# A decoder-layer kernel on eight cores: squares added on VectorE, another order around the pooling groups, a last pass in column pieces

**Profiler page.** The page is one execution under the profiler, slowest core; times in us unless marked ns, Lnnn a source line. Parts: engine busy times, 40 slices in busy tenths (PEclk is TensorE's granted clock), DMA queues, the critical chain, the costliest instruction groups (busy, mean ns, idle before and its releaser), DMA issues.

```text
span 7056.4 us, 112701 instructions; the slowest of 8 cores (7007.1 to 7056.4 us)
## 1 busy us (share of the span) xinstructions
PE 6852.2 (97%) x46880; PEld 4531.4 (64%) x46880; DVE 1696.2 (24%) x2977; ACT 861.9 (12%) x1384; POOL 313.3 (4%) x591
## 2 busy tenths in 40 slices
PE   8999988999999999999999999999999999999995
PEld 3655555666766666666666666666666666666663
DVE  2388600243321222212111111100111111100125
ACT  2410000233443000011000000000000000000001
POOL 0000000000000000000000000000000000000000
PEclk7899999999999999999999999999999999999997
DMA  4855666555556555677555555566655555566657
GB/s 120 204 144 145 174 163 163 137 114 138 127 123 129 115 108 111 125 152 153 117 111 117 113 112 112 130 138 142 126 114 116 112 114 112 127 139 143 124 133 173
DMA packets 201291, 929.69 MB, mean 132 GB/s; under 512 B 23552, under 2 KB 32416, under 8 KB 152544
## 3 DMA queue, kind: packets, MB, share of 16 engines
q0 software_dynamic: 86832, 482.42, 40.9%
q1 hardware_dynamic: 113968, 440.06, 19.6%
HBM read 1233.96 MB, written 259.24 MB: 212 GB/s over the span
## 4 chain that ended last, share of the span: by engine, by line
PE 92%; DMA 4%; DVE 2%; issue 1%; ACT 0%; SPq 0%; DVEq 0%; ACTq 0%
PE mb L563 89%; DMA r<-P_d 2%; PE sb L512 1%; DVE r L1186 1%; DVE r L1059 1%; PE tb L597 1%; PE ob L606 1%; PE sb L588 0%; DMA r<-x_oth 0%; DVE r L1053 0%; DMA r<-x_own 0%; PE tb L574 0%; DMA r<-kv_d 0%; DMA r<-x_row 0%; DVE r L1051 0%
## 5 line engine op out<-in xcount | busy, mean ns | idle before, releaser
L563 PE MATMUL mb<-r,r 128*128 128x384 bf16 (+3 forms) x44608 | 6654.6, 311 | 90.7 <-DMA r<-P_d 50.8
L563 PEld LDWEIGHTS mb<-r,r 128*128 128x128 bf16 x44608 | 4352.1, 98 | 2344.4 <-issue 153.5
L808 ACT ACTIVATE r<-r 128x384 f32<-128x384 f32 (+1 forms) x258 | 125.9, 489 | 3305.2 <-DVE r L1011 3305.2
L1011 DVE TENSOR_TENSOR r<-mb,r 128x384 f32<-128x384 f32 (+1 forms) x258 | 132.7, 515 | 1054.6 <-PE mb L563 1054.4
L1030 DVE TENSOR_TENSOR r<-mb,r 128x384 f32<-128x384 f32 (+1 forms) x288 | 145.1, 513 | 985.6 <-PE mb L563 977.9
L1019 DVE TENSOR_TENSOR r<-mb,r 128x384 bf16<-128x384 f32 (+1 forms) x258 | 132.8, 515 | 956.6 <-PE mb L563 956.6
L1205 POOL DMA_DIRECT2D r<-w_in x152 | 80.8, 532 | 2592.5 <-PE mb L563 2458.5
L1083 DVE SCALAR_TENSOR_TENSOR r<-r,sb 128x384 f32<-128x384 f32 (+1 forms) x224 | 111.2, 532 | 261.2 <-PE sb L588 252.2
L983 DVE TENSOR_TENSOR r<-mb,r 128x384 f32<-128x384 f32 (+1 forms) x96 | 49.2, 512 | 452.4 <-PE mb L563 450.7
L1059 DVE SCALAR_TENSOR_TENSOR r<-r,r 128x1016 bf16<-128x1016 bf16 x128 | 154.8, 1209 | 0.0
L1205 POOL DMA_DIRECT2D r<-w_down x160 | 84.8, 533 | 1206.6 <-PE mb L563 1196.9
(11 more groups left out here) (111 smaller groups left out, 1533.5 us busy)
## 6 DMA issues: line engine op xcount, KB each, us to landing
r<-w_in POOLq DMA_DIRECT2D x152, 1024.0 KB, 10.4
r<-w_gate POOLq DMA_DIRECT2D x86, 1024.0 KB, 10.0
r<-w_upf POOLq DMA_DIRECT2D x86, 1024.0 KB, 10.6
r<-w_down POOLq DMA_DIRECT2D x128, 608.0 KB, 10.5
xa_d<-r SPq DMA_DIRECT2D x96, 514.0 KB, 4.9
r<-xa_d SPq DMA_DIRECT2D x96, 514.0 KB, 11.8
ks<-ck SPq DMA_DIRECT2D x72, 512.0 KB, 4.2
vs<-cv SPq DMA_DIRECT2D x72, 512.0 KB, 4.2
```

What stands on the lines that cost most here:

```text
L563: ins = PEe.matmul(mb[g.gi % NMB][:, 0:g.n], lhsT=tile(kc), rhs=rhs(kc), start=(kc == 0), stop=(kc == g.nkc - 1))
L808: A.activation(out=sg_t[k % 4][:, 0:n], in_=sg_t[k % 4][:, 0:n], func=AF.Silu).then_inc(s_sl, 1)
L1011: TT(out=sg_t[k % 4][:, 0:n], in0=ps[:, 0:n], in1=rstdB[:, c0:c0 + n], op=ALU.mult).then_inc(s_evd, 1)
```

**Timings so far.**

| what | value |
|---|---|
| median of 3 runs | 7076.17 us (7048.0, 7076.17, 8187.27) |
| the profiled execution's own time | 7057.53 us |
| its span on the slowest core | 7056.4 us |
| spans of the 8 cores | 7007.1 to 7056.4 us |
| busy: TensorE, VectorE, ScalarE | 6852.2, 1696.2, 861.9 us |

**Reference program.**

```
h = rms_norm(x, norm_mix)                       # D = 4096
q, k, v, u, gates = split(h @ w_in)             # 3 x 3072, 2048, 2 x 4096
a  = dilated_attention(q, k, v) @ w_up_attn     # three head groups, window 128, 512, 2048
pb = (trailing_mean(u, w) - u) @ w_pool_map * pool_scale    # w = 2, 4, 8, 16: four pooling groups
x  = x + (sigmoid(gates[0]) * a + sigmoid(gates[1]) * pb) @ w_out
hf = rms_norm(x, norm_ffn)
x  = x + (silu(hf @ w_ffn_gate) * (hf @ w_ffn_up)) @ w_ffn_down     # 11008 = 86 x 128
y  = rms_norm(x, norm_final)
```

**Change tried.** At the start VectorE adds the squares of the eight chunks of a piece into one tile (accx), and TensorE sums that tile with 4 matmuls instead of summing each chunk with 4 as it comes; the chunks are also handled one group earlier. The projections in front of the four pooling groups are 4, 3, 3, 2 instead of 3, 2, 2, 2 (the total of projections is the same, so fewer are left for the attention part, and two more rows have their gates computed ahead, in PRE). The feed-forward passes are 39, 39 and 8 tiles. The down projection of the last pass (kind wz) goes through all 32 rows for one column piece after the other. Its weights are loaded into 32 tiles of their own (wk) during the gate and up projections of that pass, its residual lies in memory by pieces (xa0 to xa2) and is loaded four rows at a time (xz). The squares of a piece are added while it runs, and its rows are scaled and stored while the next piece runs. The gate results have three buffers instead of four.

```diff
-PASSES = ((0, 38), (38, 38), (76, 10))
+PASSES = ((0, 39), (39, 39), (78, 8))
 PWIN = (2, 4, 8, 16)
-PRE = [c for c in range(KC) if c % 8 < 4]
+PRE = [c for c in range(KC) if c % 8 < 4 + (c < 16)]
...
-    for pg, ahead in enumerate((3, 2, 2, 2)):
+    for pg, ahead in enumerate((4, 3, 3, 2)):
         for _ in range(ahead):
             qkv(*more.pop(0))
         for i in range(4):
...
-            c = had.pop(0)
-            ab(c)
-            order_ab.append(c)
+            for c in had[:1 + (len(had) > now[::-1].index(c) + 1)]:
+                ab(c)
+                order_ab.append(c)
+                had = had[1:]
...
+        if ti == len(PASSES) - 1:
+
+            for pi, (c0, n) in enumerate(OWN):
+                for c in range(KC):
+                    put(new(), pi, "wz", c, ti, c0, n, 0, nch)
+            break
         for c in range(KC):
             job = new()
             if nch > KC:
-                h = nch // 2
+                h = (nch + 1) // 2
                 ld = load(("w_down", c, 0, h, cc0))
-                load(("w_down", c, 0, h, cc0 + h))
+                load(("w_down", c, 0, nch - h, cc0 + h))
             else:
                 ld = load(("w_down", c, 0, nch, cc0))
             for pi, (c0, n) in enumerate(OWN):
...
 def events(groups):
-    ev = [("x", q) for q in range(8)] + [("r", 0)]
-    behind = {1: [("x", 8), ("x", 9)], 2: [("x", q) for q in (10, 11, 12)], 3: [("x", q) for q in (13, 14, 15)] + [("r", 1)],
-              4: [("x", 16), ("x", 17)], 5: [("x", q) for q in (18, 19, 20)], 6: [("x", q) for q in (21, 22, 23)] + [("r", 2)]}
+    ev = [("x", q) for q in range(8)] + [("r", 0)] + [("x", q) for q in (8, 9, 10)]
+    behind = {0: [("x", 11), ("x", 12)], 1: [("x", q) for q in (13, 14, 15)], 2: [("r", 1)],
+              3: [("x", q) for q in (16, 17, 18)], 4: [("x", 19), ("x", 20)], 5: [("x", q) for q in (21, 22, 23)], 6: [("r", 2)]}
     for c in range(32):
...
-    y_t = dout("y_t", [KC, 128, T])
+    y_p = [dout("y%d" % i, [8, 128, 4 * n]) for i, (_, n) in enumerate(OWN)]
...
+    xa_p = [dscr("xa%d" % i, [8, 128, 4 * n], F32) for i, (_, n) in enumerate(OWN)]
...
-    sqb = [R.tile([128, 4, 384], F32) for _ in range(3)]
+    sqb = [R.tile([128, 4, 384], F32) for _ in range(2)]; accx = R.tile([128, 4, 384], F32)
...
+    wk = [Region(FF + PASSES[-1][1] * T * 2 + 2048 * c, SB_HI).tile([128, 8, 128], BF16) for c in range(31)]
+    wk.append(R.tile([128, 8, 128], BF16))
+
+    xz_at = [Z0, Z0 + 6144] + [hT_lo + 6144 * i for i in range(10)] + [hT_lo + size([128, KC, T], BF16) + 6144 * i for i in range(4)]
+    xz = [Region(o, SB_HI).tile([128, 1536], F32) for o in xz_at]
...
+    def last_rows(p, c):
+
+        n = OWN[p][1]
+        t = (8 if p == 1 else 0) + c // 4
+        return t, xz[t][:, 0:4 * n].rearrange("p (r n) -> p r n", r=4)[:, c % 4, :]
+
+
+    scaled_at = lambda c: () if c < 4 else (c - 4,) if c < 28 else (2 * c - 32, 2 * c - 31)
...
-        def own_squares(q):
-            p = q // 8
+        def own_squares(p):
             n, bank = OWN[p][1], Sb[p % 2]
-            if q == 16:
+            if p == 2:
                 PEe.wait_ge(s_rt, 1)
-            PEe.wait_ge(s_sq, q + 1)
+            PEe.wait_ge(s_ad, 7 * (p + 1))
             for k in range(4):
-                ins = PEe.matmul(bank[:, 0:n], lhsT=ones_f[:, :], rhs=sqb[q % 3][:, k, 0:n], start=(q % 8 == 0 and k == 0),
-                                 stop=(q % 8 == 7 and k == 3))
+                ins = PEe.matmul(bank[:, 0:n], lhsT=ones_f[:, :], rhs=accx[:, k, 0:n], start=(k == 0), stop=(k == 3))
             ins.then_inc(s_nrm, 1)
...
         def group(g):
-            PEe.wait_ge(s_w[g.load % NSLOT], w_need[g.load])
-            slot = wslot[g.load % NSLOT]
+            if g.kind == "wz":
+                if g.pi == 0 and g.a % 8 == 0:
+                    PEe.wait_ge(s_wk[g.a // 8], 128)
+                slot = wk[g.a]
+            else:
+                PEe.wait_ge(s_w[g.load % NSLOT], w_need[g.load])
+                slot = wslot[g.load % NSLOT]
...
+        def last_sums(p):
+            c0, n = OWN[p]
+            PEe.wait_ge(s_az, 31 * (p + 1)); PEe.wait_ge(s_rr, 3)
+            PEe.matmul((Sb[0], Sb[1], Ob)[p][:, 0:n], lhsT=ones_f[:, :], rhs=acc[:, c0:c0 + n], start=True, stop=True).then_inc(s_rs, 1)
...
         for kind, i in EV:
-            if kind == "x":
+            if kind == "r":
                 own_squares(i)
...
-        rstd_sums(1)
+            if GR[i].kind == "wz" and GR[i].pi and GR[i].a == 1:
+                last_sums(GR[i].pi - 1)
+        last_sums(2)
...
         def own_squares(q):
             n = OWN[q // 8][1]
             A.wait_ge(s_x[q % NX], 16 * (q // NX + 1))
-            if q >= 3:
-                A.wait_ge(s_nrm, q - 2)
-            A.activation(out=sqb[q % 3][:, :, 0:n], in_=xb[q % NX][:, :, 0:n], func=AF.Square).then_inc(s_sq, 1)
+            if q % 8 == 0:
+                if q:
+                    A.wait_ge(s_nrm, q // 8)
+            elif q >= 3:
+                A.wait_ge(s_ad, (q - 2) - (q - 2) // 8)
+            A.activation(out=(sqb[q % 2] if q % 8 else accx)[:, :, 0:n], in_=xb[q % NX][:, :, 0:n], func=AF.Square).then_inc(s_sq, 1)
...
+            elif g.kind == "wz":
+                x = last_rows(g.pi, g.a)[1]
                 A.wait_ge(s_evd, evD[g.gi])
-                if g.a:
-                    A.wait_ge(s_acc, KC + g.a)
-                    A.activation(out=sq[:, :], in_=x2[g.a][:, :], func=AF.Square).then_inc(s_q2, 1)
+                if g.a == 0:
+                    if g.pi == 0:
+                        A.wait_ge(s_rs, 3); A.wait_ge(s_acc, KC)
+                    A.activation(out=acc[:, c0:c0 + n], in_=x, func=AF.Square).then_inc(s_qz, 1)
                 else:
-                    A.wait_ge(s_rs, 3)
-                    A.activation(out=acc[:, :], in_=x2[0][:, :], func=AF.Square).then_inc(s_acc, 1)
+                    if 31 * g.pi + max(0, g.a - 2):
+                        A.wait_ge(s_az, 31 * g.pi + max(0, g.a - 2))
+                    A.activation(out=sq[:, 512 * (g.a % 2):512 * (g.a % 2) + n], in_=x, func=AF.Square).then_inc(s_qz, 1)
+                if g.pi and g.a == 1:
+                    last_roots(g.pi - 1)
...
+        def last_roots(p):
+            c0, n = OWN[p]
+            A.wait_ge(s_rs, 4 + p); A.wait_ge(s_evd, evD[FIRST["wd"][-1] - 1])
+            A.activation(out=rstdB[:, c0:c0 + n], in_=(Sb[0], Sb[1], Ob)[p][:, 0:n], func=AF.Sqrt, scale=1.0 / D,
+                         bias=eps_t[:, 0:1]).then_inc(s_rr, 1)
...
+        def own_add(q):
+            if q % 8 == 0:
+                return
+            n = OWN[q // 8][1]
+            V.wait_ge(s_sq, q + 1)
+            if q > 1:
+                V.wait_ge(s_ad, q - 1 - (q - 1) // 8)
+            TT(out=accx[:, :, 0:n], in0=accx[:, :, 0:n], in1=sqb[q % 2][:, :, 0:n], op=ALU.add).then_inc(s_ad, 1)
...
-                if k >= 4:
+                if k >= 3:
                     V.wait_ge(s_evd, evD[g.gi - 1])
-                TT(out=sg_t[k % 4][:, 0:n], in0=ps[:, 0:n], in1=rstdB[:, c0:c0 + n], op=ALU.mult).then_inc(s_evd, 1)
...
-                final = g.b == len(PASSES) - 1
                 k = KC * (g.b + 1) + g.a
-                x = x2[g.a] if final else xr[k % 3]
+                x = xr[k % 3]
                 if g.pi == 0:
-                    if final:
...
-                if final and g.pi == 2 and g.a:
-                    add_squares(KC - 1 + g.a)
+            elif g.kind == "wz":
+                t, x = last_rows(g.pi, g.a)
+                if g.a % 4 == 0:
+                    V.wait_ge(s_xz[t], 32 if g.pi == 2 else 16)
+                V.wait_ge(s_mm, g.gi + 1)
+                TT(out=x, in0=ps[:, 0:n], in1=x, op=ALU.add).then_inc(s_evd, 1)
+                if g.a >= 2:
+                    add_last(g.pi, g.a - 1)
+                elif g.a == 0 and g.pi:
+                    add_last(g.pi - 1, 31)
+                if g.pi and g.a == 2:
+                    last_rstd(g.pi - 1)
+                if g.pi:
+                    for c in scaled_at(g.a):
+                        scale_last(g.pi - 1, c)
+
+        def add_last(p, c):
+            c0, n = OWN[p]
+            V.wait_ge(s_qz, 32 * p + c + 1)
+            if 31 * p + c > 1:
+                V.wait_ge(s_az, 31 * p + c - 1)
+            TT(out=acc[:, c0:c0 + n], in0=acc[:, c0:c0 + n], in1=sq[:, 512 * (c % 2):512 * (c % 2) + n], op=ALU.add).then_inc(s_az, 1)
+
+        def last_rstd(p):
+            c0, n = OWN[p]
+            V.wait_ge(s_rr, 4 + p)
+            V.reciprocal(out=rstdB[:, c0:c0 + n], in_=rstdB[:, c0:c0 + n]).then_inc(s_rstd, 1)
+            V.wait_ge(s_rstd, 4 + p)
+
+        def scale_last(p, c):
+            c0, n = OWN[p]
+            x = last_rows(p, c)[1]
+            V.scalar_tensor_tensor(out=x, in0=x, scalar=gfin[:, c:c + 1], in1=rstdB[:, c0:c0 + n], op0=ALU.mult,
+                                   op1=ALU.mult).then_inc(s_y, 1)
...
-        for i, (c0, n) in enumerate(OWN):
```

(167 more changed lines are left out.)

2 lines of the change are left out of this document (1 added, 1 removed).

**Forecast.** The prediction took TensorE to bound the kernel; 44 us at the start, 36 at pooling and 28 at the end sum to 108 us, from 7060 to 6952 us, eight times in ten 6905 to 7005.

**After the run.** Run time went down by 1.1%.

The kernel takes 6986.04 us after the change (median of 9 runs) against 7061.89 us before (9 runs). The ratio of after to before is 0.9889 with a 95% interval of 0.9862 to 0.9916, about 78 us less; a second comparison on another occasion gave 0.9862 (0.9828 to 0.9895). The two profiled executions lie 97 us apart (spans of 7056.4 and 6959.6 us).

The account below looks back on a forecast made before the run.

Parts of the forecast that it names:

- The pooling groups: At the pooling groups: one projection more before three of four groups removes three waits of about 12.7 us, about 36 us.
- The start: At the start, sums of pieces 2 and 3: four matmuls instead of 32 a piece save 44 us of TensorE.
- The end: Last down projection and tail: 53 us off the tail, 25 us VectorE cost in pieces 2 and 3, net 28.
- The other side: Last gate and up pass: down weights hold it up 106 us, end costs ten more; about 7068 us, slower than before.

**Why the range held and one term of the sum failed.**

The main cause of the gain is the shorter start and the shorter tail. With the start alone put back the profiled span is 52 us longer (7011.9 against 6959.6 us), with the end alone put back 44 us longer (7003.8 us). With the order of the projections alone put back it is 3 us longer (6962.9 us). The three add up to 99 us, and the profiled executions before and after lie 97 us apart. These are the slowest cores of single executions. Averaged over the eight cores the three are 48, 36 and less than 1 us, and before and after lie 86 us apart. By the ratios to the kernel before, the start is worth 44 us and the end 35 us out of 78 us, each good to some 25 us, and the old order costs nothing. The measured time is 6986 us; 6952 us were predicted, within 6905 to 7005 us.

- **The pooling groups: forecast 36 us, measured nothing.** This is the step that failed: that one projection more in front of three of the four groups would hide their waits for the pooling input, and that nothing would be paid for it elsewhere. The mechanism was right where the forecast looked: the waits for the pooling input fell from 50.8 to 13.4 us. The forecast counted this as gained and did not follow the rest of the same edit. The projections moved forward left fewer for the attention part, so two more rows had their gates computed ahead and stored; with five such rows in each of the first two groups of eight, two of them stand next to each other at four places. There the gate values are asked for with only 36 matmuls in between, and VectorE, and behind it TensorE, waits for the load: 30 us in four waits, with a lower granted clock after each (0.68 to 0.80 of full speed over the next 8 us, where it was 1.00 in the 52 us ahead of the first). With these four loads left out, so that the gates of four rows are stale values, the span fell by 40 us to 6919.2 us, 44 us below the kernel with the old order (37 us by the ratios). So the gain at the pooling groups was real, and it was given back over a thousand microseconds later.
- **The start: forecast 44 us, measured 44 to 52 us, only in part for the reason given.** The forecast took seven eighths of the sum matmuls away and held the gain to be that. With the matmuls taken away but the chunks left in their old place the span was 6986.6 us, only 25 us below the kernel with the old start (7011.9 us), and at the first pooling group it was only 15 us ahead of it (17 us on the average of the eight cores). TensorE was busy for 31 us less from its first projection to the first sum of the other half of the input (166 instead of 197 us), but waited more: 13.6 us for the chain of square, add and sum instead of 11.4 us for squares, and 13.6 instead of 4.9 us for weights, whose load hangs on a square. The other 27 us (27 us also on the average of the cores at the pooling group) came from placing the chunks one group earlier, which the forecast passed over. The early place was not tried with the sums left on TensorE, so what it is worth by itself is not shown. That the forecast's 44 us lies so near to the whole is luck: the matmuls brought some 15 to 25 us. Nor did the first piece come out even, as the forecast had it: an add of 1.8 us now stands in the chain from its last chunk to the first projection.
- **The end: forecast 28 us, measured 44 us (36 us on the average of the cores, 35 us by the ratios).** The forecast took 53 us off the tail and gave 25 us back for VectorE in pieces 2 and 3 of the last down projection, and this mechanism was right. The tail went from 81 us behind the last projection matmul to 26 us, so 55 us where 53 were forecast. The cost of VectorE in pieces 2 and 3 was seen too: the three pieces take 133 us, and ten tiles took 141 us before without their first wait, so at that rate eight would take 113 us (an estimate); that is 20 us against the 25 forecast. What the sum left out is a wait of 4.7 us for the first residual of the last stage; two tiles of it are loaded early now, and the wait is not in the trace. That makes 40 us, which lies within what was measured.
- **The range.** The pooling term was some 35 us too high and the other two were up to 8 and 16 us too low. That the sum of 108 us came within some 11 us of the 97 us between the profiled executions is luck: the errors cancelled in part. By the medians the gain is 76 us, by the ratio 78 us, and the sum is some 30 us too high, most of it the pooling term; the range was wide enough to hold that.
- **The other side.** The forecast's other side was that the down weights, which now load during the last gate and up pass, hold that pass up. They did not: TensorE shows no wait for weights there, and with the end put back the kernel is slower, not faster.

That float32 sums were worth taking off TensorE at all shows in their price: the four sum matmuls of 384 columns (two records each in the trace) take 2.82 us in the kernel after, 0.70 us each, against 5.37 us for 32 bfloat16 ones of the same width, 0.17 us each. The Trainium skill, FP8 and Floating Point Precision, TensorE Precision Notes, says that a true float32 matmul makes four passes through the array; the trace agrees, at a factor of 4.2.

```profile
80.33 2.82 PE L527 MATMUL sb<-r,r 128*128 128x384 f32 x8 [2.56 <-DVE r L958]
...
2194.13 5.37 PE L582 MATMUL mb<-r,r 128*128 128x384 bf16 x32
```

**What to carry to other kernels.**

When work is moved to fill a wait, follow what fills the hole it leaves: an order in which every second item is loaded ahead hides its loads by the item between, and the first pair of neighbours exposes them. When a sum is moved to another engine, its chain of operations becomes longer, so give it an earlier place in the plan as well; here the place brought 27 us on top of the 15 to 25 us of the matmuls saved. A tail of scaling and storing can be cut to its last piece even if VectorE then limits the pieces in front of it: 55 us went and 20 us came back.

**What the runs showed that was not expected.**

A gate load that is asked for right when it is needed took 12.8 to 13.7 us in the chain that ended last, though such loads land in a median of 6.2 us after issue. Two of them go out together there, with loads of weights on either side; whether that is what slows them is not shown. And a wait of 7 to 8 us cost TensorE more than its length: between the first score matmul and the w_out groups, 30 us of waits came with some 10 us more of busy time for the same matmuls.
